# Tiles split before their norms, weights by blocks, the prompt's bank first, idle products: an encoder layer on one core

### What does this kernel compute?

```
x += [norm_a(window attention) | norm_b(neighbourhood attention)] @ w_out
x += expert-choice SwiGLU of rmsnorm(x)   (16 experts, each takes 128 sample and 64 prompt rows)
y  = rmsnorm(x)
```

### What does the change do?

- `project`: PE begins with 60 products of 128 x 256 on zeros in bf16 (POOL sets the zeros), into a bank that is used later.
- `attend`: blocks 0 to 3 of `w_out` are loaded when the last sample window block is done, blocks 4 to 7 when the last sample block is. At step N PE turns the raw tile 0 (64 x 64 transposes in place of 128 x 128), at step N+1 ACT copies its high part, and DVE takes the low part at N+2 and N+3. Squares, root, refinement and scaling of tile 0 are no longer here; ACT makes the high parts of blocks 0 and 1 of `w_out` at N-1 and N+2, and DVE none of the low ones. The last block's store moves to the start of `mix`.
- `mix`: tiles 0 and 1 are split raw. Their products with blocks 0 to 3 and with blocks 4 to 7 go to two pairs of banks, and each pair is multiplied by its root while it is added to x (four adds of 512 columns in place of two). The squares and the one root of both tiles are taken after the splits. Tile 0's products go by blocks, high parts first, with a wait for the block's low part ahead of its last two. DVE splits all eight blocks. Tiles 2 to 11 keep the old way.
- `experts`: 40 idle products after the lists are turned, 8 after the first rows are turned. In the last expert PE does the prompt's products of chunks 22 and 23 first, then the sample's of both; the prompt's rows are finished and written first. Three products with the final gain go from DVE to POOL. The finished tiles' roots are taken in three batches, and their norms end at chunk 20.

```diff
+WAITING = [60, 40, 8]
...
+            pe.wait_ge(eps_set, 2)
+            for _ in range(WAITING[0]):
+                nc.tensor.matmul(near_ps[G_TILES - 1][:, 0:2 * P], blank[:, 0:P], blank, start=True, stop=True)
...
-                if bi == SAMPLE_DONE:
-                    for j in range(DT):
+                if bi in (WINDOWS_DONE, SAMPLE_DONE):
+                    for j in range(QA) if bi == WINDOWS_DONE else range(QA, DT):
                         sp.dma_start(lead.w[:, j, :], d["w_out"][j]).then_inc(lead.w_in[j], 16)
...
+                if u == N - 1:
+                    split(0)
+                if u == N + 1:
+                    for k in range(2):
+                        act.wait_ge(lead.turned, k + 1)
+                        act.activation(lead.m_hi[:, :, ROW_HALF[k]], by_block(lead_ps[k]), ACT.Copy).then_inc(lead.hi_m, 1)
                 if u == N + 2:
-                    act.wait_ge(lead.squared, 2)
-                    act.activation(lead.rt[:], lead.ss[:], ACT.Sqrt, bias=shared.eps[:],
-                                   scale=1.0 / HALF).then_inc(lead.root, 1)
...
+                    split(1)
...
+                if u >= N + 2:
+                    k = u - (N + 2)
+                    dve.wait_ge(lead.hi_m, k + 1)
+                    dve.tensor_tensor(lead.m_lo[:, :, ROW_HALF[k]], by_block(lead_ps[k]),
+                                      lead.m_hi[:, :, ROW_HALF[k]].bitcast(F32), ALU.subtract).then_inc(lead.lo_m, 1)
...
+                if u == N:
+                    pe.wait_ge(added, 2 * N)
+                    pe.wait_ge(lead.o_in[0], 16)
+                    turn_rows(nc, lead_ps, lead.o[0], ident, lead.turned)
...
+            for j in range(2, 4):
+                split(j)
+            square_o(0, slice(0, 2))
+            for j in range(4, DT):
+                split(j)
+            raise_m(1)
+            square_o(1, slice(2, 4))
+            take_root1(lead_cols)
             act.wait_ge(ready, 1)
...
+            for j in range(DT):
+                split(j)
+            lower(1)
+            dve.wait_ge(root1, 1)
+            inverse_root(dve, refined, 0, lead.ss[:, lead_cols], lead.rt[:, lead_cols], [tmp1[:, i, :] for i in range(3)],
+                         lead.rs[:, lead_cols], 1.0 / HALF)
+            for s in range(1, TILES + 1):
                 t, n = s - 1, s + 1
...
+                if t == 0:
+                    add_a(t)
+                if t < FIRST:
+                    add_b(t)
+                else:
+                    add_x(t)
...
+            def open_tile(tiles):
...
+                for j in tiles:
+                    out, start, stop = (A_BANKS if j < 4 else B_BANKS)[0], j % 4 == 0, j % 4 == 3
+                    pe.wait_ge(hi_w, j + 1)
...
+                    pe.wait_ge(lo_w, j + 1)
...
+                if s == 1:
+                    project(s, 0, range(4))
+                    project(s, 1, range(4)).then_inc(projected, 1)
...
             turn_choice(nc, pe, route, ch, ident)
+            fill(WAITING[1])
             pe.wait_ge(gathered_s, 16)
             turn_x(x_s, x_ps)
             pe.wait_ge(gathered_p, 16)
             turn_x(x_p, p_banks)
+            fill(WAITING[2])
...
+                        if last and c == P_LAST - 1:
+                            multiply_down(c, y_ps[k], ROWS4 * part, sample=False)
+                            pe.wait_ge(lo_w, e * W_CHUNKS + P_LAST + 1 + SLOTS)
+                            done = multiply_down(c + 1, y_ps[k], ROWS4 * (part + 1), sample=False)
+                        elif last and c == P_LAST:
+                            multiply_down(c - 1, y_ps[k], ROWS4 * (part - 1), prompt=False)
+                            done = multiply_down(c, y_ps[k], ROWS4 * part, prompt=False)
...
+                    if last and c == DOWN_STEP[0]:
+                        split(e * W_CHUNKS, c + AHEAD)
+                        lower_last(0)
+                        finish_squares(c)
+                        square_last(0, 1)
+                        square_last(0, 0)
+                    elif last and c == P_LAST:
+                        lower_last(1)
+                        square_last(1, 1)
+                        root_last(1)
+                        act.wait_ge(gained, 3)
+                        act.wait_ge(refined, (len(FIN_ROOTS) + 1) * REFINE)
+                        act.activation(last_p, last_p, ACT.Copy, scale=last_rs[0:P_CAP, 1:2]).then_inc(rooted_p, 1)
+                    elif last and c == W_CHUNKS:
+                        square_last(1, 0)
+                        root_last(0)
...
         @block.gpsimd
...
+            for k in range(HALVES):
+                c = slice(k * WIDE, (k + 1) * WIDE)
+                pool.wait_ge(added_p, k + 1)
+                pool.tensor_tensor(last_p[:, c], y_p[:, c], gain[0:P_CAP, c], ALU.mult).then_inc(gained, 1)
+                if k == 0:
+                    pool.wait_ge(added_s, k + 1)
+                    pool.tensor_tensor(last_s[:, c], y_s[:, c], gain[:, c], ALU.mult).then_inc(gained, 1)
...
-FIN_SQUARES = [5, 6, 7, 8, 9, 10, 13, 14, 16, 17, 18, 19]
-FIN_ROOTS = [11, 20]
-FIN_NORMS = [12, 13, 14, 15, 16, 17, 20, 21, 21, 22, 22, 23]
+FIN_SQUARES = [5, 6, 7, 8, 9, 10, 13, 14, 16, 17, 18, 20]
+FIN_ROOTS = [11, 16, 20]
+FIN_NORMS = [12, 13, 14, 15, 16, 17, 17, 18, 18, 20, 20, 20]
```

More of the change, by code:

```diff
@@ L138, in __init__, with store, by_block, turn_rows @@
         self.stored = [sem(f"ld_stored{i}") for i in range(O_SLOTS)]
+    def store(self, sp, d, b, bi):
+        slot = bi % O_SLOTS
+        if b.window:
+            sp.dma_start(d["o"][b.tile][:, 0:512], self.out[:, slot, :]).then_inc(self.stored[slot], 16)
+        else:
+            rows = d["o_grid"][(b.group // GRID_W) + b.q_row:(b.group // GRID_W) + b.q_row + Q_ROWS,
+                               b.strip * Q_COLS:(b.strip + 1) * Q_COLS, 512:1024]
+            sp.dma_start(rows, self.out[:, slot, :]).then_inc(self.stored[slot], 16)
+ROW_HALF = [slice(k * P // 2, (k + 1) * P // 2) for k in range(2)]
+def by_block(turned):
+    return turned[:].rearrange("p (j c) -> p j c", j=DT)
+def turn_rows(nc, banks, src, ident, turned):
+    for j in range(DT):
+        both_halves = [nc.tensor.transpose(banks[k][:, j * P // 2:(j + 1) * P // 2],
+                                           src[ROW_HALF[k], j * P:(j + 1) * P],
+                                           ident[ROW_HALF[k], ROW_HALF[k]]) for k in range(2)]
+    for last in both_halves:
+        last.then_inc(turned, 1)
 class Route:
@@ L746, in _ @@
                 sp.wait_ge(scaled, PAIRS * (bi + 1))
[L748 to L753, removed]
+                if bi + 1 < len(blocks):
+                    lead.store(sp, d, b, bi)
+                if not b.window:
                     if b.number + BIASES < len(near_start):
@@ L1099, in mix, with bank_of @@
         LAST = TILES - 1
-        ROW_HALF = [slice(k * P // 2, (k + 1) * P // 2) for k in range(2)]
-        def by_block(turned):
-            return turned[:].rearrange("p (j c) -> p j c", j=DT)
+        A_BANKS, B_BANKS = [2, 4], [6, 2]
+        def bank_of(t):
+            return 4 if t % 2 == 0 else 2
         def refined_with(n):
-            return REFINE * (n + 1 + max(0, n - 2))
+            return REFINE * (n + max(0, n - 2))
         @block.scalar
         def _(act):
-            squares = 2
+            squares = 0
             def square(src, dst):
@@ L1317, in turn_merged @@
-            def turn_merged(n):
-                pe.wait_ge(normed1, 2 * n + 2)
-                if n >= 1:
-                    pe.wait_ge(lo_m, 2 * n)
-                turn(bank[0:2], merged, turned1)
+                if s == 0:
+                    return open_tile(tiles)
+                if s == 1:
+                    for i in tiles:
+                        last = project(s, i // 4, [4 + i % 4])
+                    return last
+                if s < TILES:
+                    return project(s, 1, tiles)
@@ L1923, in _, with fill @@
             pe.sem_inc(y_summed, START)
+            def fill(n):
+                both = ident[:].bitcast(BF16)
+                for _ in range(n):
+                    nc.tensor.matmul(up_ps[:, 0, 0:2 * P], both[:, 0:P], both, start=True, stop=True)
             turn_choice(nc, pe, route, ch, ident)
+            fill(WAITING[1])
             pe.wait_ge(gathered_s, 16)
@@ L1942, in multiply_up, with multiply_down @@
                     last.then_inc(chunk_done, 1)
-                def multiply_down(c, out, first_row):
+                def multiply_down(c, out, first_row, sample=True, prompt=True):
                     slot = c % SLOTS
```

395 lines of the change are left out of this document (194 added, 201 removed).

### What did one profiled run look like?

How to read it: one execution, slowest core, us unless ns; L and a number is a source line. 1 busy time by engine, 2 the same in 40 slices (tenths; PEclk the granted TensorE clock), 3 DMA queues, 4 the chain that set the end, 5 groups by cost and what they waited for, 6 DMA issues and landing times.

```text
span 2502.1 us, 42899 instructions
## 1 busy us (share of the span) xinstructions
PE 2428.1 (97%) x16262; PEld 2170.2 (87%) x16262; DVE 1678.2 (67%) x2520; ACT 1459.8 (58%) x2054; POOL 160.1 (6%) x168
## 2 busy tenths in 40 slices
PE   7999999989959999999999999999999999999997
PEld 6888867767659999898999989899998989999896
DVE  6355289854777667676666767676666767666676
ACT  4332188877645656655555656556565655656574
POOL 0000000000010101011010101101010110101010
PEclk9999999989979999999999999999999999999998
DMA  7353254354366767677676767767676776767695
GB/s 248 123 179 111 62 163 163 110 203 162 118 247 235 253 224 259 229 251 253 231 253 225 254 228 255 249 238 245 225 259 229 257 238 241 251 226 260 223 330 208
DMA packets 104548, 545.26 MB, mean 218 GB/s; under 512 B 11344, under 2 KB 19920, under 8 KB 54800
## 3 DMA queue, kind: packets, MB, share of 16 engines
q1 hardware_dynamic: 97072, 518.19, 58.9%
q0 software_dynamic: 7392, 25.96, 4.5%
HBM read 503.21 MB, written 40.89 MB: 217 GB/s over the span
## 4 chain that ended last, share of the span: by engine, by line
PE 69%; DVE 2%; ACT 1%; DMA 1%; issue 0%; POOL 0%; SPq 0%; DVEq 0%; ACTq 0%; POOLq 0%
PE ex_gate_ps L1938 16%; PE ex_up_ps L1938 16%; PE ex_gate_ps L1940 7%; PE ex_up_ps L1940 7%; PE ex_down_ps L1952 2%; PE ex_down_ps L1955 2%; PE ex_down_ps L1953 2%; PE ex_down_ps L1954 2%; PE ex_down_ps L1956 2%; PE ex_up_ps L1952 2%; PE ex_up_ps L1954 2%; PE ex_up_ps L1955 2%; PE ex_up_ps L1956 2%; PE ex_up_ps L1953 2%; PE ex_turn_ps L1914 0%; DMA fi_x<-acc_scratch 0%
## 5 line engine op out<-in xcount | busy, mean ns | idle before, releaser
L1793 DVE TENSOR_TENSOR ex_w_lo<-ex_w,ex_w_hi 128x2048 fp32r<-128x2048 f32 x384 | 879.9, 2292 | 450.3 <-ACT ex_w_hi L1705 444.2
L1705 ACT ACTIVATE ex_w_hi<-ex_w 128x2048 fp32r<-128x2048 f32 x384 | 733.5, 1910 | 209.4 <-PE ex_down_ps L1956 106.8
L1938 PE MATMUL ex_gate_ps<-ex_xt,ex_w_hi 128*128 128x384 f32 x2048 | 593.9, 360 | 1.8 <-DVE ex_xt L1799 1.8
L1938 PE MATMUL ex_up_ps<-ex_xt,ex_w_hi 128*128 128x384 f32 x2048 | 592.1, 359 | 0.0
L1940 PE MATMUL ex_gate_ps<-ex_xt,ex_w_lo 128*128 128x192 f32 x2048 | 513.6, 251 | 0.0
L1940 PE MATMUL ex_up_ps<-ex_xt,ex_w_lo 128*128 128x192 f32 x2048 | 512.7, 250 | 0.0
L1940 PEld LDWEIGHTS ex_gate_ps<-ex_xt,ex_w_lo 128*128 128x128 f32 x2048 | 392.3, 192 | 0.6
L1940 PEld LDWEIGHTS ex_up_ps<-ex_xt,ex_w_lo 128*128 128x128 f32 x2048 | 391.2, 191 | 0.0
L1938 PEld LDWEIGHTS ex_gate_ps<-ex_xt,ex_w_hi 128*128 128x128 f32 x2048 | 385.6, 188 | 2.5 <-issue 1.9
L1938 PEld LDWEIGHTS ex_up_ps<-ex_xt,ex_w_hi 128*128 128x128 f32 x2048 | 384.4, 188 | 0.0
L1725 ACT ACTIVATE ex_gate_low<-ex_gate_ps 128x384 f32<-128x384 f32 x128 | 63.0, 492 | 208.1 <-PE ex_gate_ps L1940 208.1
(11 more groups left out here) (298 smaller groups left out, 4011.4 us busy)
## 6 DMA issues: line engine op xcount, KB each, us to landing
ex_w<-in_w_experts SPq DMA_DIRECT2D x384, 1024.0 KB, 4.8
pj_w<-in_w_in SPq DMA_DIRECT2D x54, 512.0 KB, 3.7
pj_xr<-in_xt SPq DMA_DIRECT2D x12, 512.0 KB, 6.4
o_scratch<-ld_out SPq DMA_DIRECT2D x24, 256.0 KB, 4.1
at_bias<-in_near_bias SPq DMA_DIRECT2D x4, 1536.0 KB, 8.8
q_p<-in_x SPq DMA_DIRECT2D x12, 512.0 KB, 4.4
acc_scratch<-k_p SPq DMA_DIRECT2D x12, 512.0 KB, 5.3
h_scratch<-q_p SPq DMA_DIRECT2D x12, 512.0 KB, 2.9
```

The costliest lines, as they stand in the source:

```text
L1705: act.activation(w_hi[:, c % SLOTS, :], w[:, c % SLOTS, :], ACT.Copy).then_inc(hi_w, 1)
L1793: dve.tensor_tensor(w_lo[:, c % SLOTS, :], w[:, c % SLOTS, :], w_hi[:, c % SLOTS, :].bitcast(F32), ALU.subtract).then_inc(lo_w, 1)
L1938: nc.tensor.matmul(out[:, b, 0:2 * CAP], w_hi[:, slot, f], xt[:, k, :, :].rearrange("p h c -> p (h c)"), start=k == 0, stop=False)
```

### How long did it take before?

| what | us |
|---|---|
| median of 3 runs (2501.69 to 2505.68) | 2502.47 |
| the profiled execution, its own time | 2503.91 |
| its span, first to last instruction | 2502.1 |
| PE busy | 2428.1 |
| DVE busy | 1678.2 |
| ACT busy | 1459.8 |
| POOL busy | 160.1 |

### What happened to the run time?

Faster: a run takes 0.53% less time than it did.

The changed kernel takes 2489.59 us (median of 6 runs, 2487.44 to 2491.51) where the kernel before took 2503.49 beside it (6 runs); the ratio is 0.9947, 95% interval 0.9935 to 0.9958. That is faster by 13.3 us (10.5 to 16.3 by the interval), clear of the 0.2% that a measurement can tell. The forecast said 8.6 us and a range down to 2489.5. The sign holds and the size does not; the range holds by 0.09 us, and that is luck, since the kernel before came out 1.02 slower here than the 2502.47 from which the forecast was reckoned.

A forecast was written before the change was run, and what follows sets the result against it. PE was busy 2428.1 of 2502.1 us, so gains lay where it stood still or ran at its lower clock. Opening 0, mixer -4.0, experts -2.1 and end -2.5 gave -8.6: 2493.9 against 2502.47 us, range 2489.5 to 2499.0.

The forecast's parts named there:

- Opening, 0: Start of `project`: 60 idle products gain nothing, because data and not PE sets the pace; term 0.
- a sign named for being wrong: Anywhere idle products stand: the forecast is wrong if they still run when data has landed; no size given.
- Block change, -5.6: From `attend` to `mix`: PE starts at 510.1 instead of 515.72, as root, scaling and weight splits leave the path.
- what stays behind DVE's last output is at most the two low parts of the tile, 1.29 together, and a handover: At the block change: with this work behind 507.94, DVE ends at 509.6 and PE starts at 510.1.
- The stall of tile 2, +1.6: In `mix`: the root's later chain makes PE wait about 1.6 us before tile 2; best none, worst twice that.
- Tile 0's products themselves cost the same: Start of `mix`: no change in tile 0's products, since the clock before was still low 6 us in.
- The rival in which the clock falls once more in tile 2's wait: In `mix`: root's chain and clock fall give back the mixer's gain; mixer 0, in all -4.6, 2497.9; chance 0.15.
- Experts' opening, -2.1: Start of `experts`: 40 idle products let chunk 0 run at full clock, 2.1 us saved, between 0 and -2.6.
- End, -2.5: After the last product: earlier sample's add and one write fewer, ideal -3.5, less a discount for POOL's gain products.
- The rival's price: At the end: POOL and DVE hold each other up, end only -1.2, in all -7.3, 2495.2; chance 0.20.
- the second case, "more than that": Whole kernel: PE starts at 509.1, no tile 2 stall, all of the end won: -12.7, 2489.8; chance 0.12.

The follow-up runs named there:

- loads late: The changed kernel with all eight blocks of w_out loaded when the last sample block is done, as before the change: 2498.36 us.
- second profile: Profile of the changed kernel run again without any edit: 2489.75 us.
- halves last: The changed kernel with both halves of tile 0's low part behind DVE's last attention output, instead of one ahead and one behind: 2490.79 us.
- no idle products: The changed kernel with all idle products taken out (60, 40 and 8 set to 0): 2492.59 us.

### Why was the prediction right or wrong, point by point?

**Opening, 0: right; the 1.54 is the loads' and not the change's.** Ahead of chunk 1 ACT waits for a load of x, squares two tiles and makes the high part of the weights, and DVE makes the low part. The end of that wait, before and after:

```profile
20.00 1.06 ACT L369 ACTIVATE pj_rs_wide<-q_s 128x1024 bf16<-128x1024 f32 x1 [4.22 <-DMA q_s<-in_x]
```

```profile
18.47 1.06 ACT L402 ACTIVATE pj_rs_wide<-q_s 128x1024 bf16<-128x1024 f32 x1 [4.20 <-DMA q_s<-in_x]
```

Chunk 1 starts 4.66 and 4.65 us after it, and 4.65 or 4.66 in all eleven profiles, eight with idle products and three without, while its start itself lies between 22.16 and 24.66. So the idle products of the opening gave nothing and cost nothing, although a sign named for being wrong was there: in the first profile they still ran 2.6 us after the data for the first product.

**Block change, -5.6: mis-sized, measured -7.35.** The step that failed is "what stays behind DVE's last output is at most the two low parts of the tile, 1.29 together, and a handover". The first half is taken ahead of that output, and there is no handover: DVE's next operation starts 0.20 after the output's start. By this PE's gap was charged at 510.1 - 507.24 = 2.86 and measured at 1.67. Of the 1.19 between them the kernel with both halves behind gives 0.60, the handover was charged at 0.37, and the rest is smaller pieces. Another 0.6 comes from `attend`'s own tail, which the forecast left as it was. From the last scores to PE's last turn (507.24 and 505.16) it took, before and after:

```profile
499.91 0.60 PE L919 MATMUL at_score<-k_p,q_p 64*128 64x192 f32 x4
```

```profile
498.44 0.59 PE L924 MATMUL at_score<-k_p,q_p 64*128 64x192 f32 x4
```

That is 7.33 and 6.72, and 6.7 in every kernel with the new `attend` but the one with the loads late. The squares that ACT no longer makes there may be the reason, but that was not tried. And the early loads, costed at nothing, carry this gain: without them PE's last turn in `attend` comes 8.0 us later, and the gain is gone.

**The stall of tile 2, +1.6: right, 1.61.** The chain was right too: without its table load the wait is 0.34. But the sum took no account of what else happens to the mixer. With the stall in it the mixer was 0.86 shorter than before. Its parts can be read from the turns of the sums, of the kernel before (the first one, 536.24, is in the earlier trace rows) and of the changed one:

```profile
550.03 0.72 PE L1311 MATMUL mx_ps<-ident,k_p 64*128 64x64 f32 x16
...
563.81 0.72 PE L1311 MATMUL mx_ps<-ident,k_p 64*128 64x64 f32 x16
...
577.61 0.71 PE L1311 MATMUL mx_ps<-ident,k_p 64*128 64x64 f32 x16
```

```profile
526.25 0.71 PE L164 MATMUL mx_ps<-ident,k_p 64*128 64x64 f32 x16
...
541.74 0.71 PE L164 MATMUL mx_ps<-ident,k_p 64*128 64x64 f32 x16
...
555.38 0.71 PE L164 MATMUL mx_ps<-ident,k_p 64*128 64x64 f32 x16
...
569.03 0.71 PE L164 MATMUL mx_ps<-ident,k_p 64*128 64x64 f32 x16
```

From the first product to the first turn it is 20.52 against 19.42 (-1.10, by the clock's phase: -0.26 in the second profile); the step with the stall is 13.79 against 15.49 (+1.70); from there to the last turn 134.43 against 132.97 (-1.46). In that last part a step takes 13.76 to 13.80 before and 13.63 to 13.71 after, 13.63 to 13.73 in every kernel with the new mixer; in the kernel with the experts' change alone it is 13.77 to 13.80. Nine shorter steps make 0.9 to 1.0 us, and a wait that is gone from the last but one the rest. The products are the same, and a single one is shorter by some 0.0025 us (0.2327 and 0.2302, each the mean of some 340 distances). The cause is open; nothing was tried for it.

**"Tile 0's products themselves cost the same": right on some executions.** In tile 0 the clock was low for 3.3 to 3.4 us in two profiles (the first, halves last), for 5.6 to 6.2 in five others, and not at all once PE had idle products before the block change. The rival in which the clock falls once more in tile 2's wait did happen, in two of the profiles (no idle products, loads late): mixer 170.32 and 170.15 against 168.65. It gives back 1.5 to 1.7 us then, not the whole gain.

**Experts' opening, -2.1: right, -2.19,** and without the idle products it is lost. Their average of 6.68/40 = 0.167 was just above the 0.16 from which they were to cost; the rows landed 7.4 us after the lists' turn in place of 7.1, and nothing was lost.

**End, -2.5: right in sum, -2.87, and wrong in its steps.** The sample's add was to start 0.2 us after the last product. It started 1.63 after: DVE was still at the prompt's root, since three norms and the prompt's two adds stood ahead of it. The scaling ended 5.65 after the last product, not 4.4, so this step gave 0.86 and not 2.25. The write that no longer stands last gave 1.31, as forecast. Another 0.59 was not forecast: the last write now starts 0.28 us after its rows are scaled, in place of 0.87 (2490.56 to 2491.43), and 0.28 in every kernel that writes the prompt first; why the first write of the two starts later was not tried. What is left, 0.1, lies behind the last write.

POOL's products do hold DVE up, as the rival said: 2.10 for a step of 0.13, and 0.59 beside the third product for a step of 0.16, together 2.4 us on a DVE that had only 0.79 of idle time between these steps. The rival's price, an end of -1.2, did not come, because the same move took three products of 0.68 off DVE. Net it is a loss of 0.79 to the scaling, within the discount that the forecast took. The Trainium skill, "SBUF — State Buffer", section "SBUF: two separate sides", gives the lock for VectorE operations with two inputs in SBUF or in a two-port mode. The step of 0.59 has two inputs; the one of 2.10 has one tensor as its input, and no run here shows which mode it ran in.

**The whole:** 13.3 by the ratio against 8.6. The mechanism was right in the block change, the stall and the experts' opening; at the end the sum came out right with two wrong steps. The term of the block change was 1.75 too small, the mixer's 2.5 (the steps 1.5, the rest the clock's phase), and the opening's chance added 1.5 in the profile. The number fits the second case, "more than that" (2489.8), and its conditions do not: tile 2 did stall, and the end did not give all of its 3.5. The range's lower edge, 2489.5, was put at this case; with the case's own sum as the edge the time would lie just outside. Two small sums of the forecast are half a microsecond off by their own terms (the opening's idle products end at 9.1 and not 9.5, the experts' at 715.2 and not 715.7), and nothing hangs on them.

### What carries over to other kernels?

Where a block's end is followed by another block's first product, list what stands behind the last result on each engine, in order of issue: in this kernel that and 0.46 us were the gap, before and after, and "waiting for the sequencer" was a name for the engine that ends last. An operation that is moved into the time of an earlier stage needs its data there: price the early load by what its absence would hold up, in the queue of the engine that waits. And a gap of a microsecond or two on PE can cost more than itself: in this kernel the low clock around it took 1.6 or 2.4 us, and work without purpose ahead of it took that back. Before a change at the end of a stretch is credited, ask which engine ends last there: here PE's earlier end was worth only what DVE could follow.

### What did the runs show that was not expected?

The clock's fall differs at the same place in the same kernel: around the same 1.40 us of idle time it was low from 508.2 to 511.6 in one execution and from 505.8 to 512.6 in the next, 0.8 us of mixer time apart. In the same wait of 1.61 to 1.65 us it fell in two profiles and stayed up in five; after the same 1.52 us at the start of `attend` it fell in two of eleven. The runs of one kernel differ by as much (2487.4 to 2491.5); the landing of the first loads adds up to 2.4 us more. And two engines that share no data held each other up: two products of 512 columns on POOL stretched a step of DVE from 0.13 to 2.10 us.
